# Two more matmuls of 512 columns into an unused bank beside each of the first two of the last three expert tiles

### What is the reference?

```python
def chunk(args):
    xc, ec, gc = args
    act = jnp.einsum('cd,chkd->chk', xc, expert_u[ec])
    w = gc * jax.nn.gelu(act)
    return jnp.einsum('chk,chkd->cd', w, expert_v[ec])
...
h = h + gate2 * rmsnorm(y2, g_post2[l])
```

### Which lines change?

Behind tile 61 and behind tile 62 TensorE runs two more matmuls of 128x128 weights (`ones`) by 512 columns into bank 2. Nothing reads that result. No wait, no transfer and no other engine's program is changed.

```diff
@@ -1149,6 +1149,10 @@
                 if FULL - BUSY <= n < FULL:
 
                     matmul(bank[2][:], ones[:], xn2d[:, 0, :], True, True)
+                if FULL <= n < SLOTS - 1:
+
+                    for _ in range(2):
+                        matmul(bank[2][:], ones[:], xn2d[:, 0, :], True, True)
                 if n == LATE_ADA[-1] + 2:
                     ada_sum_rows(3)
             fold_squares(SSY, 3)
```

### What did one profiled run look like?

One profiled execution on the slowest core, in us unless ns is written; L12 is line 12 of the kernel. 1 busy time (PEld: TensorE's weight loads), 2 busy tenths in 40 slices (PEclk: granted clock), 3 DMA queues, 4 the chain that ended last, 5 costly groups with the idle time before them and its releaser, 6 DMA issues.

```text
span 388.4 us, 3081 instructions; the slowest of 8 cores (385.2 to 388.4 us)
## 1 busy us (share of the span) xinstructions
PE 242.3 (62%) x969; PEld 93.8 (24%) x969; DVE 217.5 (56%) x438; ACT 105.8 (27%) x292; POOL 85.0 (22%) x92
## 2 busy tenths in 40 slices
PE   0619689998822893983518566474662656666854
PEld 0619675335301222541101001020000111100211
DVE  2879639777482303351498766974449733334442
ACT  1342221133100022230416232072220732222233
POOL 4034020000000000034105444134321263223300
PEclk9857899699985987998556755567555585555895
DMA  7999999999999999999999999999999999999981
GB/s 204 327 331 346 295 366 339 341 343 343 348 334 346 343 322 343 340 333 345 348 341 336 339 334 339 341 335 350 334 343 339 340 331 342 335 341 338 331 292 38
DMA packets 18134, 126.77 MB, mean 326 GB/s; under 512 B 2035, under 2 KB 2307, under 8 KB 3523
## 3 DMA queue, kind: packets, MB, share of 16 engines
q0 software_dynamic: 9648, 67.11, 50.7%
q1 hardware_dynamic: 8290, 59.30, 45.2%
q10 hardware_dynamic: 180, 0.16, 0.1%
HBM read 126.31 MB, written 0.26 MB: 326 GB/s over the span
## 4 chain that ended last, share of the span: by engine, by line
DMA 48%; PE 22%; DVE 19%; ACT 5%; issue 3%; POOL 1%; POOLq 0%; SPq 0%; DVEq 0%
DMA raw<-in_expert_uv,eidx 29%; PE bank L874 21%; DMA ring<-in_wstream 14%; DVE mod L603 6%; DMA raw<-in_expert_uv,last_idx 5%; DVE raw L851 3%; POOL raw L407 1%; DVE xw L653 1%; ACT wd L561 1%; ACT L553 1%; ACT L539 1%; ACT wg L557 1%; DVE cand L819 1%; DVE cand L822 1%; PE bank L1088 1%
## 5 line engine op out<-in xcount | busy, mean ns | idle before, releaser
L874 PE MATMUL bank<-raw,wd 128*64 128x512 f32 x256 | 107.5, 953 | 79.7 <-ACT wd L561 74.3
L851 DVE SCALAR_TENSOR_TENSOR raw<-raw,xn2d 128x1024 f32<-128x1024 f32 x64 | 77.7, 1224 | 90.6 <-DMA raw<-in_expert_uv,eidx 85.9
L407 POOL DMA_INDIRECT raw<-in_expert_uv,eidx x61 | 64.7, 1061 | 232.9 <-DVE eidx L826 116.7
L603 DVE SCALAR_TENSOR_TENSOR mod<-ring,csm,mod 128x512 f32<-128x512 f32 (+1 forms) x64 | 66.0, 1031 | 10.1 <-DMA ring<-in_wstream 5.5
L874 PEld LDWEIGHTS bank<-raw,wd 128*64 128x64 f32 x256 | 19.3, 191 | 165.9 <-ACT wd L561 149.7
L553 ACT ACTIVATE gel<-actv 128x1 f32<-128x1 f32 x64 | 12.9, 201 | 127.4 <-DVE raw L851 127.3
L874 PE MATMUL bank<-ring,xw 128*64 128x512 f32 (+1 forms) x80 | 24.0, 656 | 1.5 <-DMA ring<-in_wstream 1.5
L561 ACT ACTIVATE wd<-keep,wg 128x64 f32<-128x64 f32 x64 | 22.2, 348 | 2.1
L557 ACT ACTIVATE wg<-gate,gel 128x1 f32<-128x1 f32 x64 | 18.8, 294 | 2.1
L874 PE MATMUL bank<-ring,xn2T 128*64 128x256 f32 x128 | 16.1, 409 | 0.7 <-ACT xn2T L521 0.7
L924 PE MATMUL bank<-latw,xa 128*128 128x160 f32 x64 | 12.9, 368 | 5.7 <-ACT xa L450 5.7
(11 more groups left out here) (192 smaller groups left out, 265.0 us busy)
## 6 DMA issues: line engine op xcount, KB each, us to landing
ring<-in_wstream SPq DMA_DIRECT2D x50, 1024.0 KB, 20.6
latw<-in_lat_w SPq DMA_DIRECT2D x2, 832.0 KB, 25.5
tab<-in_tab SPq DMA_DIRECT2D x1, 1571.5 KB, 37.2
xa<-in_xa_rest SPq DMA_DIRECT2D x1, 1536.0 KB, 20.4
key_sb<-in_keys SPq DMA_DIRECT2D x1, 1024.0 KB, 25.0
raw<-in_expert_uv,eidx POOLq DMA_INDIRECT x61, 19.8
xa<-in_xa_first SPq DMA_DIRECT2D x1, 512.0 KB, 8.5
wkT<-in_k_upT SPq DMA_DIRECT2D x1, 256.0 KB, 35.0
```

Of the source, the lines that this page charges most:

```text
L407: nc.gpsimd.indirect_dma_start(raw[:, n % NB].rearrange("p a d -> p (a d)"), None, expert_uv, index).then_inc(s_got[n % NB], 16)
L603: last = v.scalar_tensor_tensor(m, rows_in, csm[:, 2, k:k + 1], m, ALU.mult, ALU.add)
L851: v.scalar_tensor_tensor(raw[:, n % NB, 0, :], raw[:, n % NB, 0, :], 1.0, xn2d[:].rearrange("p e n -> p (e n)"), ALU.mult, ALU.mult, accum ...
L874: return nc.tensor.matmul(o, l, r, start=bool(first), stop=bool(last))
```

### How long did it take before?

| what | value |
|---|---|
| time, median of 3 | 389.65 us |
| the profiled execution's own time | 390.11 us |
| its span, slowest core (core 3) | 388.4 us |
| spans of cores 0 to 7 | 387.7, 386.8, 385.9, 388.4, 385.2, 386.3, 385.4, 386.6 us |
| mean granted clock of cores 0 to 7 | 0.717, 0.706, 0.747, 0.715, 0.754, 0.742, 0.724, 0.745 |
| PE busy, share of the span | 242.3 us, 62% |
| DVE busy | 217.5 us, 56% |
| ACT busy | 105.8 us, 27% |
| chain that ended last, by engine | DMA 48%, PE 22%, DVE 19%, ACT 5% |

### Did it help?

New time over old: 1.0034, so close to no change.

The kernel now takes 390.99 us (median of 15 runs, 390.13 to 398.55) against 389.65 us before (15 runs, 388.75 to 399.17). The ratio is 1.0034, with a 95% interval of 1.002 to 1.0048: slower by a third of a per cent. The highest value of each kernel comes from a slow execution (in the one of 398.55 us two cores of one die took 396.8 and 393.2 us against 386.9 to 388.8 on the other six), and the ratio leaves both out.

What follows compares the result with a forecast made beforehand. TensorE was taken to bound the kernel's end. Core 3's 4.2 us of fillers, less 1.5 from the gap and 1.5 or more from full clock, gave about 1 us later, plus 0.4 allowance: 391.0 us, range 389.7 to 393.4.

Steps and rivals of the forecast that it cites:

- TensorE is on the path here: Kernel end: after the last v rows land, output waits for tile 63's matmuls; fillers ahead delay them unless an idle gap fits.
- The size of a filler: Behind tiles 61 and 62: 1.13 us for one filler's two records, about 1.07 where the next follows without a gap.
- the unbroken run: Core 3 from tile 61: tiles 1.0, 1.0 and 1.1 us, filler pairs 2.1 each, ending about 384.4 if the clock holds.
- the first pair overruns the wait by 0.6 us: Behind tile 61 on core 3: the first filler pair exceeds the 1.49 us gap by about 0.6 us.
- the fillers hold the clock at 1.00: Last tiles: with fillers the clock stays full instead of falling from 1.00 to 0.50 near 379.
- the two slow-clocked tiles would win 1.5 us back: Core 3's tiles 62 and 63, 3.68 us together at the fallen clock, regain 1.5 us or more at full clock.
- the prediction's main sum: Core 3: loses 4.2 us to fillers, wins 1.5 from the gap and 1.5 or more from full clock: about 1 later.
- the slowest core ends about 1 us later: Kernel end: cores 3 and 1 draw level, so the slowest core ends about 1 us later, plus an allowance of 0.4.
- the added 0.4 us: Allowance of 0.4 us on the slowest core's end, for cores where the clock still dips.
- core 1, whose clock had held, would lose over 2 us and draw level with core 3: Core 1, with no slow clock to repair, ends its tiles at 384.4 instead of 381.98, some 2.4 us later.
- The first: Clock holds through tail and fold, late tile 62 data hides the first pair: 1.5 us gained for 2 of fillers, 389.2.
- The second: Clock falls near 379 all the same, fillers run at half speed: 3 us or more later, about 393 us.

### Why was the prediction right?

**The main cause.** The change puts four fillers (matmuls whose result nothing reads), 3.83 us of work at full clock, into TensorE's queue just ahead of the last two real tiles. The wait for tile 62's v rows, 1.44 us on core 1 and 1.72 in the mean before, hides most of the first pair: tile 62 started 2.80 us after tile 61 in the mean of sixteen cores (two executions) before and starts 2.92 or 2.93 after it with the change. Almost nothing hides the second pair: tile 63 started 1.23 to 1.31 us after tile 62 on the cores that kept the clock and starts 2.92 or 2.93 after it with the change, some 1.65 us later. What the fillers give back, a clock that no longer falls, is worth 1.0 us on nine of those sixteen cores, 0.6 in the mean. So the end of tile 63 comes 0.1 + 1.65 - 0.6, about 1.2 us later. With only the pair behind tile 62 the kernel was 2.0 us slower, with only the pair behind tile 61 0.7 us faster. That these two add up to 1.4 us, near the whole change's 1.34, is no proof by itself, since with only the second pair the clock fell on three cores and with the whole change on none.

**That TensorE is on the path here: right.** With the change every core takes 6.93 us from tile 61's start to tile 63's end, against 5.71 in the mean over two profiled executions before. That difference of 1.22 us is nearly the whole measured 1.34. It is 1.8 us on a core that had kept its clock (5.12) and 0.8 on one that had not (6.16).

**The size of a filler: too large.** The prediction took about 1.07 us, from one filler's record of 1.13 us. Measured from its start to the next start, a single filler takes 1.05 us and a pair 1.91 to 1.92, so 0.96 each (the pair's record shows 1.98). With that, the unbroken run is 6.93 us where the prediction had 7.3.

**That the first pair overruns the wait by 0.6 us: right in kind.** At 1.91 us against waits of 1.4 to 1.5 on cores 1 and 3 it is about 0.4, and in the mean 0.1; the two cores that waited 2.19 us for tile 62 before lose nothing by it.

**That the fillers hold the clock at 1.00: right.** Before, nine of the sixteen cores in two executions fell to 0.50 (1.2 GHz) ahead of tile 63's end, and their stretch was 1.0 us longer than that of the seven others (6.16 against 5.12). In the four kernels with one, two or four fillers in the wait behind tile 61 none of 32 cores fell there; with that wait left empty twelve of 24 did: the nine, and three of eight with only the pair behind tile 62, where the pair then took up to 3.62 us in front of tile 63. The Trainium skill, "TensorE: Matmul & The Clock Gate", section "HAM oscillation — how this bites in real kernels", describes a kernel whose waits for data make the clock drop so that the next tiles start slow; by that rule, filling the wait behind tile 61 is what helps, and these counts (none of 32 against twelve of 24) agree. On core 3 the clock had fallen before tile 62 started; on eight of the twelve it fell only after that.

**That the two slow-clocked tiles would win 1.5 us back: right for that core, not for the mean.** Core 3's tiles 62 and 63 took 3.68 us together before, and 1.94 at full clock with only the pair behind tile 61. Over the cores that fell, the fall cost 1.0 us up to tile 63's end. On five of the nine it was still at 0.50 in the fold behind tile 63, whose matmul took 0.59 us there against 0.38 at full clock, a gain of 0.2 us that the prediction's main sum left out.

**That the slowest core ends about 1 us later, with 0.4 us added for cores where the clock still dips: right in time, partly by luck.** The sum started from core 3 of one execution, whose stretch was 6.25 us where the mean is 5.71, so it had more to regain from the clock than a core usually has. With the true length of the fillers that sum gives 0.7 us, half a microsecond less than the 1.22 that the stretch grew by. Two errors the other way made up for it: the filler counted 0.11 us too long four times over, 0.4 us in all, and the added 0.4 us, which has no support, since the clock didn't dip in that stretch with the change. In the pair of profiled executions the slowest span rose by only 0.6 us (388.4 to 389.0); over 15 runs each the medians differ by 1.34. That core 1, whose clock had held, would lose over 2 us and draw level with core 3 was right: its tiles ended at 384.15 against 381.98, and it was the slowest core after.

**The two ways out that were named.** The first was a gain, down to 389.2 us, by tile 62's data landing late enough to hide the first pair. Two cores before did wait that long, 2.19 us, and their stretches of 5.59 and 6.55 us were still below the 6.93 with the change: nothing pays for the second pair, which costs 2.0 us alone. Its sum doesn't come out either: 1.5 us gained for 2 us of fillers reaches 389.2 only with about 1 us from a faster fold, and the fold's matmul gains 0.2. The second was a loss of 3 us or more, by a fall near 379 us all the same. It needs the wait behind tile 61 empty: with only the pair behind tile 62, three cores came near it (8.44 to 8.62 us against the mean of 5.71).

### What carries over to other kernels?

Work put into an engine's queue only to keep its clock up is free as long as it fits into a wait that is there anyway, and beyond that it costs about its full duration if the engine is on the path. So put it where the last wait is, count its length from its start to the next start, and put none where the next real piece follows at once: here one pair in the wait gained 0.7 us and a second pair behind it cost 2.0. When a cause touches only some cores or some executions, take its price from all cores and more than one execution, not from the slowest core of a single profile.

### What did the runs show of the hardware that was not expected?

The granted clock can fall after TensorE has taken up work again, not only in the pause; so it was on eight of the twelve cores that fell in this stretch. Core 0 of the kernel before, its tiles 62 and 63 and its stretches (length, PE busy, PEclk, DMA share, GB/s):

```profile
379.68 1.08 PE L874 MATMUL bank<-raw,wd 128*64 128x512 f32 x4 [1.77 <-DMA raw<-in_expert_uv,last_idx]
380.92 1.74 PE L874 MATMUL bank<-raw,wd 128*64 128x512 f32 x4 [0.16 <-DMA raw<-in_expert_uv,last_idx]
380.00:381.00 1.00, 0.84 (x6) 1.00 0.04 16
381.00:382.00 1.00, 1.00 (x4) 0.60 0.00 0
```

In the kernel with only the pair behind tile 62, core 7 was idle until 384.94, worked without a pause from there at 1.00, and was at 0.51 in the stretch from 386 to 387. In the stretch from 389 to 390 its mean was 0.78, on the way back to 1.00. And the length of the last pause alone doesn't decide: core 4 of the kernel before waited 2.19 us for the rows of tile 62 and stayed at 1.00, while core 3 waited 1.49 us and was at 0.50. Core 4:

```profile
378.05 1.08 PE L874 MATMUL bank<-raw,wd 128*64 128x512 f32 x4 [2.19 <-DMA raw<-in_expert_uv,last_idx]
379.30 1.08 PE L874 MATMUL bank<-raw,wd 128*64 128x512 f32 x4 [0.16 <-DMA raw<-in_expert_uv,last_idx]
```

Two pairs of fillers with a real tile between them took 3.83 us, four in a row 3.63, though the matmuls are the same. From start to next start at full clock, one filler took 1.05 us, two in a row 1.91 and four 3.63: about 0.86 us each and 0.2 more for each row of fillers. A real tile took 0.86 us ahead of another tile that was ready and 1.01 ahead of a filler. So each change from one kind to the other cost 0.15 to 0.2 us. Why wasn't tried.
